# A rough inverse root by square root and reciprocal in place of logarithm and exponential

### What does this kernel compute?

```python
def rms_norm(x, g):
    xf = x.astype(jnp.float32)
    y = xf * lax.rsqrt(jnp.mean(xf * xf, axis=-1, keepdims=True) + EPS)
    return (y * g.astype(jnp.float32)).astype(x.dtype)

def head_group_norm(y):
    mu = jnp.mean(y, axis=-1, keepdims=True)
    yc = y - mu
    return yc * lax.rsqrt(jnp.mean(yc * yc, axis=-1, keepdims=True) + EPS)
...
    for i in range(DEPTH):
        a = rms_norm(h, g_mix[i])
        proj = a @ w_in[i]
        ...
        ret = head_group_norm(chunkwise_retention(q, k, v)).reshape(b, s, RET_V)
        ...
        h = h + merged @ w_out[i]
        h = h + peer_ffn(rms_norm(h, g_ffn[i]), w_peer_q[i], peer_k1[i], peer_k2[i], peer_u[i], peer_v[i])
        ple = p[i] @ w_ple_proj[i]
        h = h + jax.nn.sigmoid(rms_norm(h, g_ple[i]) @ w_ple_gate[i]) * ple
    return rms_norm(h, g_final)
```

### What was edited?

ScalarE writes a square root where it wrote a logarithm and then an exponential. VectorE waits for it, inverts `nt0` in place, makes the scaled copy of the mean, and goes through the same Newton step. The semaphores count one step of ScalarE for each norm where they counted two; in the loop over heads VectorE counts one step more.

```diff
-            def rough_rstd(ps, slot, done, count):
-
-                act.activation(nt0[ps][:, :], slot[:, 0:(TS, TDN, T)[ps]], ACT.Ln, bias=eps_t[:, 0:1]).then_inc(done, 1)
-                act.wait_ge(done, count + 1)
-                act.activation(nt0[ps][:, :], nt0[ps][:, :], ACT.Exp, scale=-0.5).then_inc(done, 1)
+            def rough_std(ps, slot, done):
+
+                act.activation(nt0[ps][:, :], slot[:, 0:(TS, TDN, T)[ps]], ACT.Sqrt, bias=eps_t[:, 0:1]).then_inc(done, 1)
...
             def newton(ps, slot, rough, rough_done, drained, value):
 
                 n0, n1, n2 = nt0[ps][:, :], nt1[ps][:, :], nt2[ps][:, :]
-                dve.wait_ge(rough, rough_done - 1)
+                dve.wait_ge(rough, rough_done)
+                steps.mark(dve.reciprocal(n0, n0))
                 dve.tensor_scalar(n1, slot[:, 0:(TS, TDN, T)[ps]], -0.5, -0.5 * EPS, ALU.mult, ALU.add) \
                     .then_inc(drained, 1)
-                dve.wait_ge(rough, rough_done)
+                settled()
                 steps.then(dve.tensor_tensor(n2, n0, n0, ALU.mult))
                 dve.wait_ge(drained, value)
                 steps.then(dve.tensor_tensor(n2, n2, n1, ALU.mult))
                 steps.then(dve.scalar_tensor_tensor(n0, n2, 1.5, n0, ALU.add, ALU.mult))
```

More of the change, by code:

```diff
@@ L995, in square @@
                 act.activation(sqb[ps][:, c % 2, :], src, ACT.Square).then_inc(sq_done, 1)
-            def rough_rstd(ps, slot, done, count):
-                act.activation(nt0[ps][:, :], slot[:, 0:(TS, TDN, T)[ps]], ACT.Ln, bias=eps_t[:, 0:1]).then_inc(done, 1)
-                act.wait_ge(done, count + 1)
-                act.activation(nt0[ps][:, :], nt0[ps][:, :], ACT.Exp, scale=-0.5).then_inc(done, 1)
+            def rough_std(ps, slot, done):
+                act.activation(nt0[ps][:, :], slot[:, 0:(TS, TDN, T)[ps]], ACT.Sqrt, bias=eps_t[:, 0:1]).then_inc(done, 1)
             def norm_std(norm, ps, slot):
                 act.wait_ge(stat_filled, norm + 1)
-                rough_rstd(ps, scr[slot], std_done, 2 * norm)
+                rough_std(ps, scr[slot], std_done)
             def hi_rows(dst, norm, ps):
@@ L1076, in head @@
                     act.wait_ge(scr_filled, m.filled("var"))
-                    rough_rstd(ps, scr[1], gstd_done, 2 * (heads - 1))
+                    rough_std(ps, scr[1], gstd_done)
                 if not last:
@@ L1422, in _, with settled @@
             steps = Steps(dve, dve_step)
+            def settled():
+                dve.wait_ge(dve_step, steps.n)
             def add_square(norm, c, ps):
@@ L1445, in norm_rstd @@
             def norm_rstd(norm, ps, slot):
-                newton(ps, scr[slot], std_done, 2 * norm + 2, stat_drained, norm + 1)
+                newton(ps, scr[slot], std_done, norm + 1, stat_drained, norm + 1)
             def norm_rows(norm, ps, first, which, dst_lo, dst_hi, spare=lambda: None):
@@ L1482, in _ @@
             norm_rows(0, 0, 0, 0, a_lo[0], a_hi[0])
-            def settled():
-                dve.wait_ge(dve_step, steps.n)
             def rank(src, v, rest, pairs, pairs_left, index, value):
@@ L1704, in head @@
                         lo_of(ps, DC, mix_lo[ps], mix_hi[ps], range(1, 4))
-                    newton(ps, scr[1], gstd_done, 2 * heads, scr_drained[1], m.drained("var"))
+                    newton(ps, scr[1], gstd_done, heads, scr_drained[1], m.drained("var"))
                     for e in range(2):
@@ L1743, in mixers @@
                     with dve.Fori(1, HEADS) as h:
-                        inside = steps.enter(h - 1, 6 + 3 + 2 + 2)
+                        inside = steps.enter(h - 1, 6 + 4 + 2 + 2)
                         head(h, ps)
```

### What did one profiled run look like?

How to read it: one execution, slowest core, us unless ns; L and a number is a source line. 1 busy time by engine, 2 the same in 40 slices (tenths; PEclk the granted TensorE clock), 3 DMA queues, 4 the chain that set the end, 5 groups by cost and what they waited for, 6 DMA issues and landing times. The chain is left out here.

```text
span 3680.1 us, 59182 instructions
## 1 busy us (share of the span) xinstructions
PE 3420.2 (93%) x22379; PEld 3353.9 (91%) x22379; DVE 2709.3 (74%) x4191; ACT 1195.2 (32%) x1855; POOL 2170.0 (59%) x1406
## 2 busy tenths in 40 slices
PE   7899978989999889899999999998999999989987
PEld 6799978989999789899999999997999999989965
DVE  5524368676886666998989898652888888888854
ACT  2310131232221233455656555542222222222232
POOL 5478755323687555566666666664666666656521
PEclk9999989999999899999999999998999999999998
DMA  4233322112688768788888888897988989979701
GB/s 150 81 114 122 130 97 69 61 48 74 230 312 304 257 217 280 250 314 291 314 293 307 305 307 308 320 345 248 316 307 304 315 314 317 323 267 325 244 18 63
DMA packets 324155, 851.86 MB, mean 231 GB/s; under 512 B 27536, under 2 KB 125328, under 8 KB 320656
## 3 DMA queue, kind: packets, MB, share of 16 engines
q0 software_dynamic: 110592, 402.70, 30.6%
q1 hardware_dynamic: 72864, 258.15, 20.5%
q10 hardware_dynamic: 140528, 188.78, 14.7%
HBM read 754.62 MB, written 94.90 MB: 231 GB/s over the span
## 5 line engine op out<-in xcount | busy, mean ns | idle before, releaser
L582 POOL TENSOR_TENSOR w_lo<-raw,w_hi 128x1024 fp32r<-128x1024 f32 x206 | 544.8, 2645 | 434.4 <-ACT w_hi L1017 430.6
L681 PE MATMUL main<-mix_hi,w_hi 128*128 128x320 f32 (+1 forms) x2816 | 689.9, 319 | 52.9 <-issue 17.1
L681 PE MATMUL main<-mix_lo,w_hi 128*128 128x320 f32 (+1 forms) x2816 | 677.2, 314 | 0.0
L681 PE MATMUL main<-mix_hi,w_lo 128*128 128x320 f32 (+1 forms) x2816 | 676.3, 314 | 0.0
L609 POOL DMA_INDIRECT rows<-v_rows,s_idx x384 | 391.4, 1019 | 335.2 <-DVE scr L1632 273.2
L681 PEld LDWEIGHTS main<-mix_hi,w_hi 128*128 128x128 f32 x2816 | 480.7, 191 | 57.8 <-issue 40.5
L1632 DVE SCALAR_TENSOR_TENSOR scr<-rows,s_dot,scr 128x1024 f32<-128x1024 f32 x381 | 487.9, 1281 | 45.1 <-DMA rows<-v_rows,s_idx 34.6
L926 PE MATMUL main<-h_hi,v_hi 128*128 128x320 f32 x2048 | 474.9, 313 | 38.0 <-DVE res L2022 20.8
L681 PE MATMUL main<-a_hi,w_hi 128*128 128x320 f32 (+1 forms) x1728 | 466.7, 324 | 34.4 <-POOL w_lo L582 18.2
L609 POOL DMA_INDIRECT rows<-u_rows,s_idx x384 | 390.2, 1016 | 162.3 <-DVE s_dot L1625 85.2
L681 PEld LDWEIGHTS main<-mix_lo,w_hi 128*128 128x128 f32 x2816 | 484.0, 191 | 0.0
(11 more groups left out here) (243 smaller groups left out, 5310.7 us busy)
## 6 DMA issues: line engine op xcount, KB each, us to landing
raw<-stream SPq DMA_DIRECT2D x474, 512.0 KB
act_d<-actb ACTq DMA_DIRECT2D x128, 320.0 KB
gate_d<-gbuf ACTq DMA_DIRECT2D x20, 2048.0 KB, 10.1
h<-act_d ACTq DMA_DIRECT2D x128, 320.0 KB
gate_in<-gate_d ACTq DMA_DIRECT2D x31, 1280.0 KB
rows<-u_rows,s_idx POOLq DMA_INDIRECT x384
rows<-v_rows,s_idx POOLq DMA_INDIRECT x384
score_d<-stage ACTq DMA_DIRECT2D x16, 320.0 KB
```

Source lines behind the costliest of these rows:

```text
L582: pool.tensor_tensor(w_lo[:, s, :], raw[:, s, :], w_hi[:, s, :].bitcast(F32), ALU.subtract) \
L681: last = pe.matmul(main[s][:, dst:dst + n], wt[:, s, c * P:(c + 1) * P], rows[:, c, src:src + n], start=(c == 0 and wt is w_hi and rows is ...
```

### How fast was the old version?

| | before |
|---|---|
| time, median of 3 runs | 3687.8 us (3678.93 to 3694.53) |
| time of the profiled execution | 3681.89 us |
| its span | 3680.1 us |
| mean granted TensorE clock | 0.966 |
| TensorE busy | 3420.2 us, 93% |
| VectorE busy | 2709.3 us, 74% |
| ScalarE busy | 1195.2 us, 32% |
| GpSimd busy | 2170.0 us, 59% |

### Faster or slower?

New time over old: 1.0104, so slower.

The changed kernel takes 3724.3 us (median of 4 runs, 3721.4 to 3728.0) against 3689.2 us before (4 runs, 3678.9 to 3694.5): a ratio of 1.0104, with a 95% interval of 1.0089 to 1.0118, so 33 to 44 us slower. The forecast sum was 25 us, a time of 3712 us.

A forecast was written before the change was run, and what follows sets the result against it. TensorE sets the pace overall, but around a norm the ScalarE-to-VectorE chain counts. Token norms (10.0 and 1.1 + 1.1 + 2.7) and head norms (4.4 and 5.4) sum to about 25 us: 3712 us, range 3697 to 3727.

The forecast's parts named there:

- The reciprocal runs at 5.8 ns an element: VectorE's inversion in each norm: 203 ns on 8 columns, less about 0.16 us fixed, gives 5.8 ns each against a product's 1.05.
- the prediction's rival: Reciprocal runs at a product's rate; narrow norms gain a little, 1024 nothing; about 3682 us; within 0.5% was given 0.26.
- A wide norm grows by 5.0 us: Norms of 1024 columns: reciprocal 6.1 plus scaled copy 1.2 minus table load and exponential 2.3; both on the path, 10.0 us.
- Three narrower token norms add 4.9 us: The three narrower norms that hold back a projection lie on the path: 1.1 + 1.1 + 2.7 us.
- the one within the queries is hidden: The narrower token norm amid the queries was taken to be off the path and was counted at nothing.
- All four narrow head norms, 4.4 us: Heads of 384 columns: TensorE waits for the copy behind VectorE's normalized rows, so all four count, 1.1 us a norm.
- half of the four wide ones, 5.4 us: Head norms of 640 columns: growth of 2.7 us a norm, of which half of the four was counted.
- The 2.7 and 1.1 us a norm: Growth claimed for a norm of 640 and of 384 columns, said to be scaled by width from the wide norm's 5.0.

### Why was the prediction right in direction and too small?

- *The reciprocal runs at 5.8 ns an element, 6.1 us at 1024 columns, 3.9 at 640, 2.4 at 384.* Near: it took 6.55, 4.15 and 2.55 us, 6.25 ns an element, so all three were 6 to 7% low. A reciprocal of 8 columns, 203 ns, beside a product of 128, was enough to see that it isn't a product's rate; the prediction's rival, that all but a product's rate in those 203 ns is start-up, fell.
- *A wide norm grows by 5.0 us, and both count in full, 10.0 us.* Right for the last norm: 5.1 us between the two traces. The one before it showed 1.9 us in the trace.
- *Three narrower token norms add 4.9 us; the one within the queries is hidden.* With the two wide ones the token norms cost 11 us when the change was made in them alone (3698.0 us against 3687.2, an interval of 7 to 15), where 15 were forecast. The hidden one was not always hidden: in the trace of the full change VectorE was late behind it, and TensorE waited 4.3 us in the first wide head for a product that took 2.85 us beside a subtraction of GpSimd, where it took 0.83 before. That wait did not show when the change was made in one kind of norm alone.
- *All four narrow head norms, 4.4 us, and half of the four wide ones, 5.4 us.* This is the step that failed: the term was mis-sized. With square root and reciprocal in the heads alone the kernel took 3718.9 us, 32 over the kernel before (26 to 38), where the term was 9.8. In the traces of the full change the head turns (a turn is the time from one head norm to the next) grew by 31.2 us. The half for the wide heads had no row behind it. The 2.7 and 1.1 us a norm were called scaled by width, which would give 3.1 and 1.9 from 5.0; they come out with the table load kept at 1.28 us, as it should be.

That the sum of 25 us came as near to 35 as it did owes something to luck: by the runs with one kind of norm changed, the token norms were forecast 4 us too dear and the heads 22 us too cheap. (The two runs together make 43 us, more than the 35 of the full change, whose interval reaches to 44.)

The main cause of the measured 35 us (33 to 44) is therefore in the retention heads: of the 42.6 us between the two traces their turns hold 31.2. By the timelines that has three parts.

The largest, about 15 us, is the longer chain from ScalarE's function through VectorE to the normalized rows: 1.4 us in each of the first three narrow heads, 0.4 in the last, and 2.7 in each of the four wide ones. That is near the prediction's 1.1 and 2.7 a norm, but all four wide heads count and not half of them.

The second, about 9 us, is VectorE's products of two SBUF operands that start while GpSimd subtracts for the weights' low half, and end behind that subtraction: of the 32 such products behind the eight head norms three did so before and nine after. In a narrow head the last pair of products was through in 1.87 us before, a third of a microsecond after the subtraction had begun, and after the change it took 3.79.

The rest is some 7 us. In the narrow heads 4.3 of it come behind TensorE's wait, with a lower clock: the wait for the copy behind the rows grew from 2.83 to 5.24 us, and the next six products took 2.92 us instead of 1.56 at a granted clock that fell from 1.00 to 0.92 over the turn. The other 2.4 us, in the wide heads, were not taken apart.

An experiment bears this division out in the main. With GpSimd's subtraction cut to an eighth in both kernels, so that VectorE hardly meets it, the head turns grew by 14.4 us and not by 31.2: 0.4 to 0.8 in a narrow head, at a granted clock of 1.00 in the first three, and 2.5 to 3.8 in a wide one. The prediction priced an instruction on its own and took the rest of VectorE's chain, and TensorE's clock, as they stood.

A faster instruction in the reciprocal's place is no cure by itself: with one that runs at a product's rate when alone the kernel still took 3705.6 us, 18 over the kernel before. That instruction has two SBUF inputs and took 2.79 us for 0.56 us of work in the narrow heads, for it ran where the table load and the exponential had kept VectorE out of GpSimd's way. What a fast instruction of one SBUF input would leave of the loss isn't shown.

What stays open: with the cut subtraction the change still costs 32 us by the medians, where the turns make one expect some 17 us less than for the full kernels; the traced executions do differ by 26.2 us and not by 42.6, but the times of both kernels spread too far to confirm it. How the 35 us would divide at another placement of the subtraction wasn't tried either: two kernels that moved VectorE's chain by half a microsecond (the scaled copy twice in the kernel before, 3696.8 us; on ScalarE in the changed one, 3721.8 us) moved the time by less than was expected if such a shift alone decided whether a product is caught. And the lower clock doesn't need a caught product: with the scaled copy twice TensorE's wait in the first narrow turn was 2.90 us in place of 2.83, and the turn still ran at a granted clock of 0.91 and took 2.85 us more.

### What carries over to other kernels?

Price a new instruction from a small instance and a large neighbour, as here, and then lay the moved chain against the other engine's timeline: a product that starts just ahead of a 2.5 us subtraction costs its length only as long as it still starts ahead. An idle time of an engine, such as VectorE's behind ScalarE's table load, may be what keeps it clear of another, so filling it isn't free. And where TensorE waits in every turn of a loop, count every turn in full.

### What was not expected of the hardware?

- The reciprocal isn't slowed by GpSimd: at 384 columns all six took 2553 or 2554 ns, three of them with 2.4 us of subtraction beside them and one with nothing. A product of two SBUF operands, 0.56 us alone, took up to 2.8 us in the same place.
- The slowing goes both ways: GpSimd's cast, 1.04 us alone, took 1.2 to 1.3 us beside VectorE's products in the head turns (1.61 us in a wide turn with the scaled copy on ScalarE), so that a shift of VectorE can move GpSimd's subtraction as well.
- A wait of TensorE that grew by 2.4 us in a narrow turn cost it a further 1.8 us, in products that ran at the lower clock.
